# V gathers 144 to 150 issued among the last twelve U gathers of a PEER layer

## The edit

Before, the loop issued U gathers up to 64 + (m + 1) * 5 // 4 ahead of V gather m, and at m = 144 all that were left (244 to 255). Now the lead of the U gathers grows by one more a pick from m = 144 on, so that V gathers stand among them; from m = 151 on all U gathers are out. By the code the order is now U 244, 245, V 144, U 246, 247, V 145, U 248, 249, V 146, U 250 to 252, V 147, U 253, 254, V 148, U 255, V 149, V 150. The waits in front of each gather, the rings and the amount of work stay.

```diff
         sent = TOPK * AHEAD
         for m in range(EARLY_V, TOPK * NU):
-            while sent < min(TOPK * NU, TOPK * AHEAD + (m + 1) * 5 // 4):
+            ahead = TOPK * AHEAD + (m + 1) * 5 // 4 + max(0, m + 1 - PE_PICKS)
+            while sent < min(TOPK * NU, ahead if m < PE_PICKS + RV else TOPK * NU):
                 gather_u(sent // TOPK, sent % TOPK)
                 sent += 1
-            if m == PE_PICKS:
-                while sent < TOPK * NU:
-                    gather_u(sent // TOPK, sent % TOPK)
-                    sent += 1
             gather_v(m // TOPK, m % TOPK)
```

## The computation

```python
def chunk(args):                       # 128 tokens: hx 128x2048, e and gw 128x8x16
    hx, e, gw = args
    a = jax.nn.gelu(jnp.einsum('td,thkd->thk', hx, expert_u[e]))
    return jnp.einsum('thk,thkd->td', gw * a, expert_v[e])
...
x = _layernorm(ALPHA * h + _peer(h, ...), ln2_g[l], ln2_b[l])
```

## Baseline

| What | Value |
|---|---|
| Median of 3 runs | 1741.77 us (1740.83 to 1743.17) |
| Profiled execution: its time, its span | 1741.31 us, 1739.3 us |
| VectorE busy | 1346.8 us (77%) |
| TensorE busy | 1532.7 us (88%) |
| GpSimd busy | 968.2 us (56%) |
| DMA queue of the gathers | 485.32 MB, 68.0% of 16 engines' span |
| DMA, mean over the span | 354 GB/s |
| Chain that ended last: DMA of V gathers | 11% of the span |

### One profiled run, no edit

How to read it: one execution, slowest core, us unless ns; L and a number is a source line. 1 busy time by engine, 2 the same in 40 slices (tenths; PEclk the granted TensorE clock), 3 DMA queues, 4 the chain that set the end, 5 groups by cost and what they waited for, 6 DMA issues and landing times.

```text
span 1739.3 us, 16991 instructions
## 1 busy us (share of the span) xinstructions
PE 1532.7 (88%) x6216; PEld 953.9 (55%) x6216; DVE 1346.8 (77%) x1915; ACT 383.9 (22%) x834; POOL 968.2 (56%) x591
## 2 busy tenths in 40 slices
PE   8999999999979915888788887899989899999976
PEld 7988999988668802333333332345535554444432
DVE  5666656666797999767767888887868998788787
ACT  5565456564201212011010101020210101000000
POOL 3210000000364677887786776788888477788661
PEclk9999999999989957998889899899999889999987
DMA  9776443467699999999999999999999899999996
GB/s 320 268 267 228 122 146 113 133 201 258 256 380 419 391 425 425 410 425 425 425 427 423 414 422 418 423 413 421 422 424 425 347 381 410 409 408 408 423 428 269
DMA packets 159380, 615.39 MB, mean 354 GB/s; under 512 B 20915, under 2 KB 74255, under 8 KB 96703
## 3 DMA queue, kind: packets, MB, share of 16 engines
q0 software_dynamic: 79232, 485.32, 68.0%
q1 hardware_dynamic: 80064, 128.99, 20.7%
HBM read 683.42 MB, written 2.10 MB: 394 GB/s over the span
## 4 chain that ended last, share of the span: by engine, by line
PE 29%; POOL 23%; DVE 16%; DMA 16%; issue 14%; DVEq 2%; ACT 1%; SPq 0%; POOLq 0%; ACTq 0%
PE psum_all L592 14%; POOL v_slot L547 12%; DMA v_slot<-in_expert_v_dram,eid 11%; POOL u_slot L528 10%; DVE u_slot L1785 9%; PE psum_all L732 4%; DMA u_slot<-in_expert_u_dram,eid 4%; PE psum_all L979 3%; DVE xh L1820 2%; PE psum_all L757 1%; PE psum_all L713 1%; PE psum_all L619 1%; PE psum_all L617 1%; POOL v_slot L550 1%; PE psum_all L679 0%
## 5 line engine op out<-in xcount | busy, mean ns | idle before, releaser
L979 PE MATMUL psum_all<-v_slot,diag 128*128 128x512 f32 x1152 | 565.8, 645 | 129.3 <-DMA v_slot<-in_expert_v_dram,eid 82.6
L1785 DVE SCALAR_TENSOR_TENSOR u_slot<-u_slot,xh 128x2048 f32<-128x2048 f32 x256 | 577.8, 2289 | 130.3 <-DMA u_slot<-in_expert_u_dram,eid 128.7
L528 POOL DMA_INDIRECT u_slot<-in_expert_u_dram,eid x256 | 452.4, 1767 | 287.8 <-DVE u_slot L1785 115.2
L547 POOL DMA_INDIRECT v_slot<-in_expert_v_dram,eid x224 | 422.5, 1886 | 92.8 <-issue 64.6
L979 PEld LDWEIGHTS psum_all<-v_slot,diag 128*128 128x128 f32 x1152 | 229.0, 205 | 443.4 <-issue 262.6
L1820 DVE SCALAR_TENSOR_TENSOR xh<-v_slot,gate,xh 128x2048 f32<-128x2048 f32 x100 | 235.2, 2352 | 52.3 <-DMA v_slot<-in_expert_v_dram,eid 45.9
L1403 DVE TENSOR_TENSOR w_lo<-w_ring,w_hi 128x512 fp32r<-128x512 f32 x240 | 156.5, 688 | 78.3 <-ACT w_hi L1028 75.1
L592 PE MATMUL psum_all<-act_hi,w_hi 128*128 128x256 f32 x640 | 185.7, 290 | 1.1 <-DVE w_lo L1403 1.0
L592 PE MATMUL psum_all<-act_hi,w_lo 128*128 128x256 f32 x640 | 181.5, 284 | 0.0
L592 PE MATMUL psum_all<-act_lo,w_hi 128*128 128x256 f32 x640 | 181.5, 284 | 0.0
L1028 ACT ACTIVATE w_hi<-w_ring 128x512 fp32r<-128x512 f32 x240 | 139.5, 622 | 42.7 <-PE psum_all L592 42.6
(11 more groups left out here) (291 smaller groups left out, 1601.8 us busy)
## 6 DMA issues: line engine op xcount, KB each, us to landing
w_ring<-in_w_in_dram SPq DMA_DIRECT2D x88, 512.0 KB, 5.0
u_slot<-in_expert_v_dram SPq DMA_DIRECT2D x40, 1024.0 KB, 8.8
wo_ring<-in_w_out_dram SPq DMA_DIRECT2D x32, 512.0 KB, 4.8
wq_ring<-in_w_query_dram SPq DMA_DIRECT2D x32, 512.0 KB, 10.2
w_ring<-in_cmp_k_w_dram POOLq DMA_DIRECT2D x16, 512.0 KB, 5.9
w_ring<-in_cmp_v_w_dram POOLq DMA_DIRECT2D x16, 512.0 KB, 4.4
u_slot<-in_expert_u_dram,eid POOLq DMA_INDIRECT x256
v_slot<-in_expert_v_dram,eid POOLq DMA_INDIRECT x256
```

The costliest lines, as they stand in the source:

```text
L528: nc.gpsimd.indirect_dma_start(out=u_slot[m % RU][:, :], out_offset=None, in_=expert_u[0], in_offset=bass.IndirectOffsetOnAxis(ap=eid[:, n ...
L547: nc.gpsimd.indirect_dma_start(out=v_slot[m % RV][:, :], out_offset=None, in_=expert_v[0], in_offset=src, bounds_check=ROWS - 1, oob_is_er ...
L979: ins = nc.tensor.matmul(bank[(4 if n < PH else 0) + q][:, :], diag[:, n % 2, k, :], v_slot[m % RV][:, 512 * q:512 * q + 512], start=(m in ...
L1785: V.scalar_tensor_tensor(u_slot[m % RU][:, :], u_slot[m % RU][:, :], 1.0, xh[:, n // PH, :], ALU.mult, ALU.mult, accum_out=u_dot[:, n, k:k ...
```

## A guess before measuring

VectorE and DMA take turns as the limit where the change acts, then V gathers bound the end. 1741.8 - 2.4 = 1739.4, or 1740 with a part lost; predicted 1739.7 us, range 1735.5 to 1743.

## On the chip

New time over old: 1.0051, so slower.

The changed kernel takes 1751.16 us (1748.57 to 1753.19, 4 runs) against 1742.47 us of the kernel before beside it (1740.83 to 1745.23, 4 runs): a ratio of 1.0051, 95% interval 1.0037 to 1.0065. It is slower by about 8.7 us. Its profiled execution took 1748.57 us, with a span of 1746.5 us.

What follows compares the result with a forecast made beforehand.

Steps and rivals of the forecast that it cites:

- Idle DMA from 1360 to 1390 us: At 1360 to 1390 us, DMA shares of 0.79 and 0.89 leave about 4.8 us idle, where V 144 to 150 start.
- The later U gathers still arrive before their dots: In the U gathers issued after the moved V gathers: their rows still come before the dots that use them; no wait added.
- The strongest way to the other side: V transfers among the U's delay them: two more dot waits, 5.2 us, less 2.4, about 1744.6; slower by over 0.2%: 0.10.
- GpSimd should hardly wait in front of a V: At the issue of V 144 to 150: slots already free, TensorE's weighted sum done with picks 137 to 143, hardly any wait.
- The wait of 2.4 us for late V's goes: In VectorE's additions after the last dot: waits of 1.66 + 0.71 = 2.4 us for late V gathers vanish; additions run back to back.
- Transfers finished earlier mostly move the hole forward: The DMA hole at 1420 to 1424 us (share 0.66) mostly comes earlier instead of being removed.

## Review

### Why the prediction was wrong

It forecast 1739.7 us, a small gain within 1735.5 to 1743; measured were 1751.16 us, slower by 0.51% (0.37 to 0.65%). The main cause: the last three dots wait 12.6 us for their U rows, because the two of the sixteen DMA engines that lag have five of the moved V gathers to do first, partly at half pace beside the dense loads (the 5,120 rows of `expert_v` that are loaded whole). Before, these dots waited for nothing.

- **"Idle DMA from 1360 to 1390 us": misread.** The 4.8 us were read rightly, but a DMA share of 0.79 and 0.89 is a mean over 16 engines. In the kernel before, 4 to 6 packets were in flight from 1367.0 to 1370.4 us and 2 to 6 from 1379.8 to 1381.3, never fewer than two: most engines had run dry, while the two that every gather ends on still had work, and at U 255 they finished 7.5 and 11 us behind the other fourteen. For these two there was no free time to fill, and a dot waits for the last of sixteen shares.
- **"The later U gathers still arrive before their dots": this is the step that failed.** The five V's ahead of U 255 (the U gather of the last dot) cost 12.9 us on the last engine, its final share came at 1415.0 us instead of 1399.9, and the margin had been 3.6 us. It was shown by taking work from single engines: with 32 of 128 rows left out of the five V gathers, those of four engines with the two lagging ones among them, the kernel took 1741.55 us (0.9989 of before, 0.9977 to 1.0002); with 32 rows of four other engines left out, more of which would have moved, 1750.76 us (1.0047).
- **The strongest way to the other side was this very mechanism, with the wrong size.** U's delayed by V's were priced at two waits of 2.6 us, 5.2, from the largest wait seen so far; it was 12.6. Past waits of a chain do not price a delay that comes from elsewhere: the price stood in the kernel before, in the spacing of the last engine's ends: 1.5 us for V 143, and 4.0 for each of V 144 to 147, beside the dense loads. Nor did the forecast count these loads, seven of which begin from dot 248 on: with them held until the last dot, and all else as changed, in one run the last U share came at 1401.4 us and the waits of the dots were those of before.
- **"GpSimd should hardly wait in front of a V": right.** V 144 to 150 were issued from 1343.11 to 1385.44 us, each 0.30 or 0.31 us behind the instruction before it, and U 255 at 1381.13 us (before: 1380.79). Three of the seven, though, went out before 1360 us, where the DMA had no idle time.
- **"The wait of 2.4 us for late V's goes": right, but no gain from it is shown.** The first thirteen additions run back to back. With the lagging engines freed of the five V's (the 32 rows left out) the first addition starts at 1406.47 us, and the gain is 0.11% with an interval that reaches 1.0002. That is near the 2.4 us forecast, but the 90 rows left out that would have moved, 0.74 MB or by an estimate 1.7 us at 427 GB/s, may be most of it.
- **"Transfers finished earlier mostly move the hole forward": right, and too small.** With those 32 rows left out the DMA share is 0.68 and 0.69 from 1410 to 1430 us, where the kernel before had 1.00 and 0.82. In the changed kernel the hole is larger, 0.32 and 0.56 there, because the seven V slots stay full until the first addition, which starts 11.6 us later, and no gather is issued for 31.6 us.

Moving only three V gathers cost less, by the same mechanism: 4.9 us by the spacing of the ends, the last U share 7.3 us later (1407.2), 4.6 us of waits of the dots, and 1746.06 us (1.0021, 1.0012 to 1.0031).

What stays open: why the two lag was not tried by itself, as no run evened the rows out. The traces point to the picks. By these, and by the deal of rows to engines that fits the ends of V 144 to 150, the two have 873 and 870 rows of the first 144 V gathers where the mean is 808. They move a row in 0.31 us, the mean of all engines. And the lag comes and goes: in the kernel before, the last share lies 0.2 us behind the fourteenth at U 112, 9.3 at U 200, 2.1 at U 224 and 8.3 at U 240.

### What to carry to other kernels

A hole in the mean DMA share need not be room for more: look at when the last of a transfer's sixteen steps comes and how far it lies behind the fourteenth, since that engine's queue is the one that a new transfer lengthens. Before a transfer is put ahead of others in the same queue, compare the margin of those behind it (3.6 us here) with its cost on the slowest engine (1.5 us each, 4.0 beside another queue). Filling a ring early also means that nothing more can be issued until its first slot is used: the idle time comes later, and longer if the user itself is delayed.

### What was not expected of the hardware

- Sixteen engines work off their shares of a gather independently: of one gather, fourteen shares were done at 1396.7 us and the last at 1415.0. The Trainium skill, DMA: Bandwidth & Descriptors, section Why a DMA increments its semaphore by 16 and not by 1, says that the engines finish independently and that only the full 16 means that all has landed; the trace agrees.
- Which engines lag seems to follow the data here. The V gathers skip rows beyond a bound, and the two that lagged, 1 and 8 by the deal of rows named below, are those with most rows left to move. Leaving out the rows 28 to 31 of each 32 in the five V gathers ahead of the last U gather kept both of its late ends (1416.5 and 1418.5 us), leaving out rows 0 to 3 removed one (step 15 at 1398.3), and rows 0 to 7 both (1395.9 and 1401.0). The Trainium skill, DMA: Bandwidth & Descriptors, section Latency and other measured facts, says that engines 7 and 15 are usually slower in traces, with a best guess that ties it to the DMAs that GpSimd issues; rows 28 to 31 are theirs by the section The descriptor swizzle of that page of the Trainium skill, so the measurement differs on which engines are slow. By that section of the Trainium skill rows 0 to 3 are those of engines 0 and 8, and rows 4 to 7 those of 1 and 9; the runs agree with this deal.
- On the last engine a U share takes 2.5 us alone and 4.9 us beside the loads from the other queue, a V share 1.5 and 4.0. The Trainium skill, DMA: Bandwidth & Descriptors, section Queues, rings and completion order, says that an engine takes turns between the queues that have work for it; the trace agrees.
